# A decoder block's front: the first two heads' weights on two routes, and the first projections cast by ScalarE alone

**Trace summary.** How to read it: one execution, slowest core, us unless ns; L and a number is a source line. 1 busy time by engine, 2 the same in 40 slices (tenths; PEclk the granted TensorE clock), 3 DMA queues, 4 the chain that set the end, 5 groups by cost and what they waited for, 6 DMA issues and landing times.

```text
span 1311.6 us, 27245 instructions; the slowest of 8 cores (1306.5 to 1311.6 us)
## 1 busy us (share of the span) xinstructions
PE 1212.5 (92%) x9765; PEld 679.5 (52%) x9886; DVE 570.2 (43%) x1050; ACT 712.2 (54%) x1131; POOL 136.8 (10%) x186
## 2 busy tenths in 40 slices
PE   3688999999999999999898988999999999999997
PEld 2374575575566566466474554444555444444443
DVE  5674224324233332433435467961357411233367
ACT  5767787777777777677565555353333211111144
POOL 1001001002001002102111141010000001101000
PEclk9799999999999999999999999999999999999999
DMA  9943000004000001202000064243254305265024
GB/s 217 307 111 39 1 2 1 1 2 50 1 2 2 1 1 21 30 1 24 11 2 1 1 81 50 33 48 49 33 137 58 49 1 65 75 118 65 1 83 175
DMA packets 66273, 64.10 MB, mean 49 GB/s; under 512 B 2912, under 2 KB 55520, under 8 KB 66144
## 3 DMA queue, kind: packets, MB, share of 16 engines
q0 software_dynamic: 52000, 26.22, 17.6%
q1 hardware_dynamic: 14144, 36.12, 8.7%
HBM read 80.16 MB, written 8.39 MB: 68 GB/s over the span
## 4 chain that ended last, share of the span: by engine, by line
PE 82%; ACT 5%; DVE 5%; issue 5%; DMA 2%; POOL 1%; DVEq 0%; ACTq 0%; SPq 0%; POOLq 0%
PE psall L644 28%; PE psall L586 13%; PE psall L547 13%; PE psall L553 9%; PE psall L570 9%; ACT sb_P L782 5%; PE psall L712 4%; PE psall L661 3%; DMA sb_xt<-x 2%; PE psall L533 1%; PE psall L509 1%; DVE sb_KT L894 1%; PE psall L677 1%; PE psall L687 1%; DVE sb_fo L904 1%
## 5 line engine op out<-in xcount | busy, mean ns | idle before, releaser
L782 ACT ACTIVATE sb_P<-psall,sb_bias 128x256 bf16<-128x256 f32 (+3 forms) x696 | 499.6, 748 | 206.2 <-PE psall L570 202.1
L586 PE MATMUL psall<-sb_V,sb_P 128*128 128x130 bf16 x3192 | 271.4, 220 | 35.6 <-ACT sb_P L782 23.7
L644 PE MATMUL psall<-sb_hT_own,sb_wh 128*128 128x512 bf16 x1177 | 276.2, 379 | 1.5
L586 PEld LDWEIGHTS psall<-sb_V,sb_P 128*128 128x128 bf16 x3192 | 206.4, 98 | 116.6 <-issue 71.8
L644 PEld LDWEIGHTS psall<-sb_hT_own,sb_wh 128*128 128x128 bf16 x1208 | 116.2, 98 | 131.4
L570 PE MATMUL psall<-sb_QT,sb_KT 64*128 64x512 bf16 (+3 forms) x1060 | 179.1, 335 | 2.8 <-issue 1.0
L814 ACT ACTIVATE sb_tA<-psall 128x512 bf16<-128x512 f32 x96 | 57.3, 597 | 219.4 <-PE psall L644 218.0
L487 POOL TENSOR_TENSOR sb_P<-sb_P,sb_trim 128x256 bf16<-128x256 bf16 x128 | 89.3, 697 | 604.6 <-ACT sb_P L782 604.5
L547 PE MATMUL psall<-sb_hT_own,sb_wqkv 128*128 128x512 bf16 x468 | 141.4, 399 | 9.6 <-DVE sb_KT L894 4.8
L897 DVE CAST sb_V<-psall 128x512 bf16<-128x512 f32 x58 | 40.1, 692 | 161.5 <-PE psall L553 161.5
L570 PEld LDWEIGHTS psall<-sb_QT,sb_KT 64*128 64x128 bf16 x1060 | 50.8, 93 | 90.0 <-issue 46.9
(11 more groups left out here) (125 smaller groups left out, 1003.2 us busy)
## 6 DMA issues: line engine op xcount, KB each, us to landing
sb_xt<-x SPq DMA_DIRECT2D x32, 512.0 KB, 14.6
sb_wh<-w_in POOLq DMA_DIRECT2D x24, 512.0 KB, 11.4
sb_wqkv<-w_in POOLq DMA_DIRECT2D x14, 512.0 KB, 14.8
sb_o_n<-x SPq DMA_DIRECT2D x8, 512.0 KB, 10.7
sb_YA<-x SPq DMA_DIRECT2D x8, 512.0 KB, 12.0
out<-sb_o_n SPq DMA_DIRECT2D x16, 256.0 KB, 2.1
out<-sb_YA SPq DMA_DIRECT2D x16, 256.0 KB, 2.2
sb_wh<-w_a POOLq DMA_DIRECT2D x4, 512.0 KB, 10.2
```

Source lines behind the costliest of these rows:

```text
L586: mm = e.matmul(reg, lhsT=P[n % NP][:, m, i * 128:(i + 1) * 128], rhs=V[p % 2][:, NOWN * which + j, :], start=first, stop=False, skip_grou ...
L644: mm = e.matmul(bank(b), lhsT=wt[:, dc, c4 * 128:(c4 + 1) * 128], rhs=srcT[:, dc, tg * 512:(tg + 1) * 512], start=(dc == 0), stop=(dc == 7))
L782: ex = e.activation(out=P[n % NP][:, :, a:b], in_=S[:, :, a:b], func=AF.Exp, scale=0.125, bias=bias[:, col:col + 1])
```

**Old kernel.**

| what | value |
|---|---|
| median of 3 runs | 1319.61 us (1319.48 to 1321.27) |
| the profiled execution | 1312.59 us; span of its slowest core 1311.6 us |
| busy, of the span | PE 92%, ACT 54%, DVE 43%, POOL 10% |
| chain that ended last | PE 82%, ACT 5%, DVE 5%, issue 5%, DMA 2% |
| clock granted to TensorE, first six slices of 32.8 us | 0.9, 0.7, then 0.9 or more |
| token transfers | 32 of 512 KB, median 14.6 us from issue to landing |
| weights of two heads | 14 of 512 KB (as bf16), median 14.8 us |

**Reference program.**

```python
h = rms_norm(x, norm_g)
q, k, v, z_a, u, vb, z_b, g_a, g_b = split(h @ w_in)
o = diff_attention(q, k, v, lam, slopes)          # 8 heads, two maps each, causal, ALiBi
y_a = rms_norm(o, subln_g) * (1 - lam_init) * silu(z_a)
y_b = spatial_gating(gelu(u), gelu(vb), ...) * silu(z_b)
merged = sigmoid(g_a) * (y_a @ w_a) + sigmoid(g_b) * (y_b @ w_b)
y = rms_norm(x + merged @ w_out)
```

**Patch.** The first head's weights (K, Q, V) are loaded as fp32 in the tokens' queue, behind the third, fifth and seventh block, and GpSimd casts each into its place. The second head's weights go over GpSimd's queue, as before, but once the last token block has landed. ScalarE takes the root straight from the sum of squares (scale and bias in the activation). ScalarE casts all 20 units of the first head, and copies one transposed block in four instead of one in two; VectorE copies the other three. The order of the units is K, Q, V for each four blocks, and they begin at the seventh block instead of the ninth. The small tables move in SBUF to make room for the fp32 pieces (left out below, with the semaphores' declarations).

```diff
@@ -118,7 +118,7 @@
-    return [0, 1, 2, 8, 9, 10, 3, 11] + [12, 13, 14, 15] + [u for i in range(4, 8) for u in (i, 12 + i)]
+    return [u for i in range(4) for u in (i, 8 + i, 12 + i)] + [u for i in range(4, 8) for u in (i, 12 + i)]
@@ -130,7 +130,7 @@
             ready += 1
-        if t >= 8:
+        if t >= 6:
             done = min(done + 8, 8 * ready)
@@ -241,17 +246,13 @@
+                        wf = [sbuf(es1a, "wf%d" % i, [128, 8, 128], F32) for i in range(3)]
@@ -371,7 +375,7 @@
-            return NPROJ // 2 + NPROJ * (p - 1) + u + 1
+            return NPROJ * (p - 1) + u + 1
@@ -393,10 +397,10 @@
-            if t % 2 == 0:
-                eng.wait_ge(s_hta, t // 2 + 1)
+            if t % 4 == 0:
+                eng.wait_ge(s_hta, t // 4 + 1)
             else:
-                eng.wait_ge(s_htd, t // 2 + 1)
+                eng.wait_ge(s_htd, t - t // 4)
@@ -414,6 +418,14 @@
+                if t in (2, 4, 6):
+                    i = t // 2 - 1
+                    c0 = (C_K, C_Q, C_V)[i] + HEADS[0] * 128
+                    e.dma_start(out=wf[i][:], in_=w_in_d[:, c0:c0 + 128].rearrange("(dc p) c -> p dc c", p=128)
+                                ).then_inc(s_wf[i], 16)
+
+
+            e.wait_ge(s_wc, 3)
             e.dma_start(out=wst[:], in_=wst_d.rearrange("g s t -> s g t")).then_inc(s_c2, 16)
@@ -459,12 +471,20 @@
             v_ones(0)
-
-            e.wait_ge(s_x[0], 16)
-            pair_weights(0)
-
-            e.wait_ge(s_hta, NOWN)
-            e.wait_ge(s_htd, NOWN)
+            for i, wt in enumerate((wK, wQ, wV)):
+                w0 = HEADS[0] % 2 * 128
+                e.wait_ge(s_wf[i], 16)
+                e.tensor_copy(out=wt[0][:, :, w0:w0 + 128], in_=wf[i][:]).then_inc(s_wc, 1)
+
+            e.wait_ge(s_x[(NB - 1) % NX], 16 * ((NB - 1) // NX + 1))
+            for i, (wt, c0) in enumerate(((wK, C_K), (wQ, C_Q), (wV, C_V))):
+                w0 = HEADS[1] % 2 * 128
+                e.dma_start(out=wt[0][:, :, w0:w0 + 128],
+                            in_=w_in_d[:, c0 + HEADS[1] * 128:c0 + HEADS[1] * 128 + 128].rearrange(
+                                "(dc p) c -> p dc c", p=128)).then_inc(s_second[i], 16)
+
+            e.wait_ge(s_hta, NB // 4)
+            e.wait_ge(s_htd, NB - NB // 4)
             v_ones(1)
@@ -520,12 +540,13 @@
                     if q == 0 and i >= 4:
-                        e.wait_ge(s_pea if i % 2 else s_pev, (i - 4) // 2 + 1)
+                        e.wait_ge(s_pea, i - 3)
                     if q == 0:
                         for t in range(4 * (u % 4), 4 * (u % 4) + 4):
                             ht_done(e, t + NOWN * (4 <= u < 8 or u >= 16))
                 elif q == 0:
-                    e.wait_ge(s_pev, evicted(p, u) - 1)
+                    if evicted(p, u) > 1:
+                        e.wait_ge(s_pev, evicted(p, u) - 1)
                 if p == NH:
@@ -537,8 +558,15 @@
                 wi = p // 2 % 2
-                if q == 0 and p % 2 == 0 and u in (0, 8, 12):
-                    e.wait_ge(s_wqkv[wi][{0: 0, 8: 1, 12: 2}[u]], 16 * (p // 4 + 1))
+                if q == 0 and u in (0, 8, 12):
+
+                    i = {0: 0, 8: 1, 12: 2}[u]
+                    if p == 0:
+                        e.wait_ge(s_wc, i + 1)
+                    elif p == 1:
+                        e.wait_ge(s_second[i], 16)
+                    elif p % 2 == 0:
+                        e.wait_ge(s_wqkv[wi][i], 16 * (p // 4 + wi))
                 if u < 12:
@@ -559,8 +587,7 @@
                 if n == 0:
-                    e.wait_ge(s_pev, NPROJ // 2)
-                    e.wait_ge(s_pea, NPROJ // 2)
+                    e.wait_ge(s_pea, NPROJ)
                 elif n == FIRST[p]:
@@ -726,8 +753,11 @@
                 c4 = 4 * t
-                e.wait_ge(s_ms, t + 1)
-                e.activation(out=st0[:, c4 + 2:c4 + 3], in_=st0[:, c4 + 1:c4 + 2], func=AF.Sqrt).then_inc(s_rt, 1)
+                if t == 0:
+                    e.wait_ge(s_eps, 1)
+                e.wait_ge(s_sq, t + 1)
+                e.activation(out=st0[:, c4 + 2:c4 + 3], in_=st0[:, c4:c4 + 1], func=AF.Sqrt, scale=1.0 / D,
+                             bias=epsc[:, 0:1]).then_inc(s_rt, 1)
@@ -753,21 +783,20 @@
                     square(i)
-                if 0 <= i - 1 < NB:
-                    root(i - 1)
-                if 0 <= i - 3 < NB and (i - 3) % 2 == 0:
+
+                if i == 0 or 1 < i <= NB:
+                    root(max(0, i - 1))
+                if 0 <= i - 3 < NB and (i - 3) % 4 == 0:
                     evict(i - 3)
                 units = sched[i - 4] // 8 if i >= 4 else 0
                 for k in range(done, units):
-                    if k % 2:
-                        proj_evict(k)
+                    proj_evict(k)
                 done = units
             for k in range(done, NPROJ):
-                if k % 2:
-                    proj_evict(k)
-
-            e.wait_ge(s_htd, NOWN)
+                proj_evict(k)
+
+            e.wait_ge(s_htd, NB - NB // 4)
@@ -855,15 +884,9 @@
             then_next(e.memset(fst[:], 0.0))
-            then_next(e.memset(epsc[:], EPS))
+            e.memset(epsc[:], EPS).then_inc(s_eps, 1)
             then_next(e.memset(ones[:], 1.0))
             e.wait_ge(s_gbc, 16)
-
-            def mean_square(t):
-                c4 = 4 * t
-                e.wait_ge(s_sq, t + 1)
-                e.tensor_scalar(out=st0[:, c4 + 1:c4 + 2], in0=st0[:, c4:c4 + 1], scalar1=1.0 / D, scalar2=EPS,
-                                op0=ALU.mult, op1=ALU.add).then_inc(s_ms, 1)
@@ -883,9 +906,6 @@
                 e.wait_ge(s_proj, NPROJ * p + u + 1)
-                if p == 0:
-                    b = 4 + u % 4
-                    u = FIRST_UNITS[u]
                 if p == NH:
@@ -933,14 +953,10 @@
-            sched = first_schedule()
-            done = 0
             for i in range(NB + 4):
-                if 0 <= i - 1 < NB:
-                    mean_square(i - 1)
                 if 0 <= i - 2 < NB:
                     normalize(i - 2)
-                if 0 <= i - 3 < NB and (i - 3) % 2 == 1:
+                if 0 <= i - 3 < NB and (i - 3) % 4:
                     evict(i - 3)
@@ -950,16 +966,7 @@
-                units = sched[i - 4] // 8 if i >= 4 else 0
-                for k in range(done, units):
-                    if k % 2 == 0:
-                        proj_evict(0, k)
-                done = units
-            for k in range(done, NPROJ):
-                if k % 2 == 0:
-                    proj_evict(0, k)
-
-            e.wait_ge(s_hta, NOWN)
+            e.wait_ge(s_hta, NB // 4)
```

More of the change, by code:

```diff
@@ L228, in build_nc @@
             hT_oth = sbuf(es1, "hT_oth", [128, 8, NOWN * 128], BF16)
+            tri01 = sbuf(es1, "tri01", [128, 128], F32)
+            trim = sbuf(es1, "trim", [128, 128], BF16)
+            bias = sbuf(es1, "bias", [128, NBIAS], F32)
+            lamv = sbuf(es1, "lamv", [128, 4 * 64], F32)
+            junkp = sbuf(es1, "junkp", [128, 64], F32)
             V, KT, QT, wqkv, wQ, wK, wV = [], [], [], [], [], [], []
@@ L248, in build_nc @@
             wst = sbuf(es1, "wst", [128, 8, 128], F32)
-            tri01 = sbuf(es1, "tri01", [128, 128], F32)
-            trim = sbuf(es1, "trim", [128, 128], BF16)
-            bias = sbuf(es1, "bias", [128, NBIAS], F32)
             zmore = sbuf(es1, "zmore", [128, 512 * (NZ - 8)], F32)
-            lamv = sbuf(es1, "lamv", [128, 4 * 64], F32)
-            junkp = sbuf(es1, "junkp", [128, 64], F32)
         with es2:
@@ L284, in build_nc @@
         s_wz = semaphore("s_wz")
+        s_wf = [semaphore("s_wf%s" % c) for c in "kqv"]
+        s_wc = semaphore("s_wc")
+        s_second = [semaphore("s_second%s" % c) for c in "kqv"]
         s_wh = [semaphore("s_wh%d" % i) for i in range(NWB)]
@@ L291, in build_nc @@
         s_sq = semaphore("s_sq")
-        s_ms = semaphore("s_ms")
+        s_eps = semaphore("s_eps")
         s_rt = semaphore("s_rt")
```

**Effect.** About level: a run takes 0.16% less time than it did.

The changed kernel takes 1318.36 us (median) beside 1320.57 us for the kernel before on the same chip. The ratio is 0.9984, 95% interval 0.9977 to 0.9991: 2.1 us faster (1.2 to 3.0), where 8 us were forecast.

What follows compares the result with a forecast made beforehand. The front up to the first score matmul was taken as the bound, through late tokens and the pace of VectorE and ScalarE. Savings of 3.5, about 4 and 0.5 us sum to 8 us: 1311.5 us, range 1306 to 1317.

Steps and rivals of the forecast that it cites:

- take about half of the idle 7 us away, 3.5 us: ScalarE's wait after ten tiles: sending only one head's weights, half the bytes, ahead of the late tokens saves 3.5 us.
- not all: Same wait: not all of the idle 7 us goes, since the fp32 pieces stand in the tokens' own queue; no size given.
- Of VectorE's 6.1 us I count about 4 us: Tiles behind the wait: VectorE has 6.1 us less work, of which the 21 tiles' share, about 4 us, counts.
- ScalarE's forecast 2.2 us: ScalarE before the first score matmul: eight fewer copies and ten more casts leave it 2.2 us less work.
- The tail: Last square to first score matmul: root without its trip through VectorE shortens it by perhaps 0.5 us.
- What the front gains the end should gain: Whole kernel: all attention starts from the first score matmul at 97.2 us, so the end gains what the front gains.
- the second head's weights, loaded behind the last token block, cost nothing: After the last token: these weights start some 20 us before they are wanted, so they should cost nothing.
- the counter-case: Earlier units: all twelve stay at the lower clock, some 1.6 us more each, 19 us lost, time about 1331 us.

Runs made afterwards that it cites:

- The engines' part alone: Root from the sum, ScalarE's 20 casts and VectorE's three of four copies, with weights and order of the kernel before; ratio 0.9991 to that kernel.

**Why the prediction was wrong: the tokens came later, not sooner.**

The main cause of the small gain: the three fp32 weight pieces stand in the tokens' own queue and hold the first blocks back. The tenth block's square begins at 31.8 us instead of 26.4 us, the eleventh's at 37.5 us instead of 35.0 us (means over the cores). With the weights taken out of the tokens' queue and all else of the change kept, the tenth square began at 25.4 us and the eleventh at 34.3 us. From the eleventh square to the first score matmul the changed kernel is 4.9 us quicker; behind tokens that are 2.5 us late, 2.4 us of that are left at the first score matmul, and 2.1 us at the end. What the late tokens cost in all is not shown: the runs that took the pieces out of the queue lost more to late weights than they gained.

- **The step that failed: "take about half of the idle 7 us away, 3.5 us".** It went by bytes: only one head's weights ahead of the late tokens, so half the wait. The eleventh block came 2.5 us later instead, 6 us from the forecast, about what lies between the 8 us forecast and the 2.1 us measured. What the bytes did not say: in one queue the blocks wait in line behind the pieces, and the queue's issues were slowed too (on the slowest core the eleventh block's transfer was issued at 24.0 us instead of 14.3 us). The prediction named the queue as a reason for "not all" and put no price on it.
- **The idle 7 us were not the price of the second head's bytes either.** With the rest of the change kept and the weights in GpSimd's queue, the eleventh block came at 35.6 us behind both heads' weights and at 34.3 us behind one head's: half the bytes were worth 1.3 us, not 3.5. What stands right ahead of that block in its own queue, before and after, is four small tables. In the kernel before (slowest core) the tenth block landed at 26.8 us, the last table at 34.0 us and the eleventh block at 36.0 us. With the tables moved in the changed kernel, to ahead of the 21st block, the eleventh came at 34.7 us instead of 37.5 us and ScalarE did not wait for it. Yet the first score matmul came only 0.8 us sooner, as the tenth block stayed late (33.4 us): the wait ahead of one block is not the price of the front.
- **"Of VectorE's 6.1 us I count about 4 us" for the stretch from the eleventh square to the last one: the size was met, the reason was mostly wrong.** The stretch shrank by 3.8 us. With the relief of VectorE alone (root, copies and casts changed, transfers and order of units as before) it shrank by 0.9 us (46.3 to 45.3 us), because TensorE was full there; with the transfers and the order alone by 3.1 us. The 6.1 us were a sum of durations, and neighbours on VectorE overlap: up to the first score matmul its durations sum to 5.8 us less, but its busy time fell by 3.1 us (63.3 to 60.2 us, means over the cores). ScalarE's forecast 2.2 us left out that the new root takes 285 ns and not 194 ns, 2.9 us over 32 roots; its busy time fell by 1.1 us (61.0 to 59.9 us).
- **The tail, from the last square to the first score matmul: 0.5 us forecast, 1.1 us measured, most of it the clock.** Before, five cores had a granted TensorE clock of 0.89 there and took 15.2 us, three had 1.00 and took 13.7 us. In the changed kernel seven had 1.00 and took 13.3 us on average: 0.4 us at equal clock, near the forecast.
- **The parts are worth little by themselves, and that they are worth more together is not shown.** The engines' part alone took 0.9991 of the time before (0.9981 to 1.0), transfers and order alone 1.0008 (0.9999 to 1.0018), together 0.9984. Transfers and order alone bring the first score matmul from 95.9 to 96.5 us: 2.5 us lost at the eleventh block and 1.2 us in the tail against 3.1 us gained in the stretch. By the first score matmul the two parts, each alone, sum to 1.3 us (1.9 us gained and 0.6 us lost), and as one change they give 2.4 us. But 0.7 us of this difference is an eleventh block that came later with the engines' part alone than before (35.7 and 35.0 us), with the same transfers. In the stretch the engines' part gave 0.9 us with the old order and 0.7 us with the new, where ScalarE is busy for 38.3 of the 42.4 us.
- **"What the front gains the end should gain" held only roughly.** With the tables moved the first score matmul came 3.2 us sooner than before, and the kernel took 0.9988 of the time before, 1.6 us less (0.3 to 3.0). In all seven kernels the end came out 0.3 to 2.5 us worse than the first score matmul, set against the one profiled execution of the kernel before; why is open.
- **The fp32 route is not the mistake that it looks like.** The new order of the units (K, Q, V for each four blocks) wants all three weights for the first four blocks. Over GpSimd's queue they landed up to 44.7 us after issue, TensorE waited 11.0 and 5.7 us for them, and the kernel took 1.009 of the time before; with both heads' weights there it took 1.0117, with the pieces on ScalarE's queue 1.009. In the tokens' queue they landed within 13.8 us. The change pays 2.5 us of late tokens for weights that are in time.
- **Right: the second head's weights, loaded behind the last token block, cost nothing.** They were issued at 74 us, the units that use them start at 97.6 us, and TensorE shows no wait for a transfer up to 135 us.
- **Right not to believe the counter-case: "TensorE stays at that clock through all twelve".** It said that the units, begun earlier, would all run at the lower clock (3.41 us each) and cost 19 us. On the slowest core the first unit took 2.87 us and the next ones 1.74 to 1.95 us. The clock granted from 30 to 50 us rose from 0.79 to 0.98 (mean over the cores), while TensorE was busy 13.3 of these 20 us on that core, where it had been busy 10.3.

Open: an order of transfers that brings the weights in time and the tokens no later was not tried, nor the tables moved in the kernel before.

**What to carry to other kernels.**

Price a transfer by its place in a queue, not only by its bytes: in the tokens' queue the weights come in order and the tokens wait behind them; in another queue the tokens go ahead and the weights come late. Where a transfer is late, look first at what stands right ahead of it in its own queue; here it was four small tables. Before counting the relief of one engine, look whether another is full in the same stretch: VectorE's relief gave 0.9 us where TensorE had no gap and 0.7 us where ScalarE was nearly full. Count busy time and not the sum of durations where instructions overlap. A reordering changes when its inputs are wanted, so move the order and the loads together, and test them apart.

**What the runs showed of the hardware that was not expected.**

- An issue can hold its engine for long: behind two pieces with rows of 512 bytes, the third issue on ScalarE's queue took 9.46 us, and SyncE took 6.08 us for two token blocks where nine had taken 5.58 us.
- Short tables right ahead of a block hold it: with four of them moved away the eleventh block came at 34.7 us instead of 37.5 us, though they have some 0.35 MB (192, 128, 32 and 0.5 KB). Their issues alone hold SyncE from 20.7 to 23.8 us.
- A load of 0.25 MB in a second queue landed 44.7 us after its issue while the token blocks beside it landed after 13.9 us (median).
- Neighbouring instructions on VectorE overlap: in the kernel before their durations up to the first score matmul sum to 69.9 us, and it is busy for 63.3 us (means over the cores).
